# One of the two subtractions that close a batch of S5 output maps goes from GpSimd to VectorE

## The chip, the cores and the metric

The kernel runs on one core of one Trainium2 chip. The metric is the device time of one execution in microseconds (us). The engines are TensorE (PE, with its weight loads as PEld), VectorE (DVE), ScalarE (ACT), GpSimd (POOL) and SyncE (SP), which only issues DMAs here. Each engine works through its own list in order and waits on semaphores for the others.

## The reference, cut to what matters

The program is a two-layer network over 256 context and 1024 latent tokens, width 1024. Layer 0 mixes by S5 (a diagonal complex state space model in 64 groups, 16 channels and 64 states each, both directions) and by RG-LRU; layer 1 by mLSTM. The change lies in S5:

```python
bb_re = co_re[..., None] * b_re - co_im[..., None] * b_im
bb_im = co_re[..., None] * b_im + co_im[..., None] * b_re
...
pw_re, pw_im = pmag * jnp.cos(k * dai), pmag * jnp.sin(k * dai)
...
y = jnp.einsum('btgp,ghp->btgh', sr, c_re) - jnp.einsum('btgp,ghp->btgh', si, c_im)
```

The kernel cuts time into chunks of T = 8 steps. For each group it builds matrices: state maps (inputs of a chunk to its end state: powers of the state factor times B), output maps (state at a chunk's start to outputs: powers times C) and lag matrices (inputs to outputs within a chunk: output maps times B). The product of a power and an entry of C is complex; it is made of three real products and two subtractions.

## The kernel before

One loop builds the matrices, 16 batches of GB = 4 groups, two batches (s = 0 and 1) in each of 8 turns; batch b = 2i + s. The order on each engine is written out by hand.

- GpSimd (L2654 to L2675) makes the output maps. Three products of 640 elements per partition: one into the single temporary `pg1` (L2669), two into the maps `Gv[s]` (L2670, L2671), which signal `pool_g`. Then both parts become `pg1` minus themselves: the real part at L2674, the imaginary part at L2675, which signals `g_ready`. Ahead of a batch it waits for `v_mm` (TensorE has read these maps two batches ago), `g_stored` (their store) and `g_ready` of the batch before, all in program order.
- VectorE (`state_maps`, L2063 to L2065) makes three products of 512 elements for the state maps of the next batch, then (`lag_matrices`) waits for `v_mm` of this one and copies TensorE's lag products out of PSUM: two copies (L2074, L2075), the addition into `vtmp` (L2076), which counts `dve_chain` up by one, and the last addition (L2078, `v_ev`).
- TensorE transposes the state maps by matmuls against the identity, 32 per batch; ahead of the last four it waits for `g_ready`. Then come 32 small matmuls output maps times B (`v_mm`), and 16 matmuls end states (`e_mm`).
- ScalarE copies the transposed maps out (L1437), stores the output maps with a DMA after `g_ready` (L1439), and copies the end states out (L1448).

The groups of four and the two buffers of `Gv` let GpSimd work one batch ahead. Its queue holds only this loop here; the scan that follows it waits for all end states, as do VectorE's scan and TensorE's next stage (RG-LRU), and SyncE fetches TensorE's next weights after the loop's last products.

Of the kernel before, what the change touches and what calls it, by code (L numbers as in the profile page):

```python
# [17 lines left out]
ALU = mybir.AluOpType  # L18
# [14 lines left out]

G, ST, HC = 64, 64, 16
T = 8
NJ = TOK // T
NJC = CTX // T
GB = 4
NB = G // GB
SL = T + 2  # L40
LAG = 2 * T - 1

# [60 lines left out]
def build(nc, A, out):  # L103
    with ExitStack() as ctx:
# [13 lines left out]
        def sem(name):  # L118
            name = lineage(name)[0]
            if name not in sems:  # L120
                sems[name] = ctx.enter_context(nc.semaphore(name))
            return sems[name]

        def past(name, n):

            return sem(name), n + lineage(name)[1]
# [124 lines left out]
        Gv = [g.rearrange("p (g r k h) -> p g r k h", g=GB, r=2, h=HC) for g in Gb]  # L251
# [19 lines left out]
        dcol = W[0:HC, 1984:1984 + G]  # L271
        u_b = u_d.rearrange("k (g h) (s j) -> (k g) (h s) j", h=HC, s=T)
        y_b = y_d.rearrange("k (g h) (t j) -> (k g) t h j", h=HC, t=T)
# [24 lines left out]
        pg1 = rb(3840, 640)  # L298
# [485 lines left out]
        def _(pe):  # L784
# [31 lines left out]
            for k in range(2, DT):  # L816
                c, h = 1 + (k - 2) // 2, 4 * (k % 2)
# [8 lines left out]
            for (c0, n), row in zip(MODC, mod_rows):  # L826
                for b in range(0, n, P):
                    g = 2 * ((c0 + b) // P)
# [29 lines left out]
            for m in range(2, DT):  # L858
                i, s = m // 2, m % 2
# [20 lines left out]
            with pe.Fori(0, NB // 2) as i:  # L880
                for s in range(2):
                    b = 2 * i + s
                    pe.wait_ge(*past(f"x_ready{s}", i + 1))
                    pe.wait_ge(*past("eg_ready", 2 * b))
                    for r in range(2):
                        for g in range(GB):
                            if r == 1 and g == GB - 1:

                                pe.wait_ge(*past(f"g_ready{s}", i + 1))
                                pe.wait_ge(*past("v_mid", b + 1))  # L890
                                pe.wait_ge(*past("v_ev", b))
                            mm(ps[:, r, P * g:P * g + P], X[:, s, g], ident[:, :], 0, 2)
                            last = mm(ps[:, r, P * g:P * g + P], Xw[s][r][:, P * g:P * g + P], (nident, ident)[r][:, :], 1, 2)
                    last.then_inc(sem(f"x_t{s}"), 1)
                    for g in range(GB):
                        for d in range(2):
                            rw = slice(64 * d, 64 * d + 64)
                            for r in range(2):
                                last = mm(ps[0:HC, 6 + d, P * g:P * g + P], BBv[rw, s, r, :, g],
                                          Gv[s][rw, g, r, 2 * d:2 * d + T, :], r, 2)  # L900
                    last.then_inc(sem(f"v_mm{s}"), 1)
                    pe.wait_ge(*past("eg_ready", 2 * b + 2))
                    pe.wait_ge(*past(f"ub_in{s}", 16 * i + 16))
                    pe.wait_ge(*past("wz_a", b))
                    pe.wait_ge(*past("wz_v", b))
                    for r in range(2):
                        for g in range(GB):
                            last = mm(ps[:, 2 + 2 * r + g // 2, NJ * (g % 2):NJ * (g % 2) + NJ], Eg[:, r, g], Ub[:, s, g], 0, 1)
                    last.then_inc(sem(f"e_mm{s}"), 1)
# [4 lines left out]
            with pe.Fori(0, RH) as i:  # L914
# [10 lines left out]
                for u in range(4):  # L925
                    d, s = u // 2, u % 2
# [400 lines left out]
        def _(act):  # L1327
# [104 lines left out]
            def transposed_maps(i, s):  # L1432
                b = 2 * i + s
                act.wait_ge(*past(f"x_t{s}", i + 1))
                act.wait_ge(*past(f"e_mm{1 - s}", i + s))
                for r in range(2):
                    nc.scalar.activation(Eg[:, r].rearrange("p g c -> p (g c)"), ps[:, r], ACT.Copy).then_inc(sem("eg_ready"), 1)  # L1437
                act.wait_ge(*past(f"g_ready{s}", i + 1))
                act.dma_start(g_d[bass.ds(b, 1)].rearrange("b p n -> p (b n)"), Gb[s]).then_inc(sem(f"g_stored{s}"), 16)  # L1439

            def state_inputs(i, s):
# [27 lines left out]
            with act.Fori(0, RH) as i:  # L1469
# [13 lines left out]
                for u in range(4):  # L1483
                    d, s = u // 2, u % 2
# [368 lines left out]
        def _(dve):  # L1853
            V = nc.vector
            link_n = [0]
# [19 lines left out]
            for q in range(24):  # L1875
                t0, n = SEGS[q % 3]
# [164 lines left out]
            dve.wait_ge(*past("s5_tables", 1))  # L2041

            n0 = link_n[0] + 1

            def chained(n):

                dve.wait_ge(*past("dve_chain", n0 + n))

            def state_maps(i, s):
                b = 2 * i + s  # L2050
                gs = bass.ds(GB * b, GB)

                def pw(x):
                    return x[:, :, gs].rearrange("p k g -> p g k").unsqueeze(2).to_broadcast([P, GB, HC, T])

                def bb(x):
                    return x[:, :, gs].rearrange("p h g -> p g h").unsqueeze(3).to_broadcast([P, GB, HC, T])

                def xo(ap):
                    return ap.rearrange("p (g h k) -> p g h k", g=GB, h=HC)  # L2060

                dve.wait_ge(*past(f"x_t{s}", i))
                V.tensor_tensor(xo(X[:, s].rearrange("p g c -> p (g c)")), pw(PWE[:, :, 0]), bb(BBsum), ALU.mult)  # L2063
                V.tensor_tensor(xo(Xw[s][0]), pw(PWEsum), bb(BB[:, 1]), ALU.mult)
                V.tensor_tensor(xo(Xw[s][1]), pw(PWE[:, :, 1]), bb(BB[:, 0]), ALU.mult).then_inc(sem(f"x_ready{s}"), 1)  # L2065

            def lag_matrices(i, s, n):

                b = 2 * i + s
                gs = bass.ds(GB * b, GB)  # L2070
                dve.wait_ge(*past(f"v_mm{s}", i + 1))
                dve.wait_ge(*past("v_stored", 16 * b))
                bank = [ps[0:HC, 6 + d].rearrange("p (g k h) -> p g k h", g=GB, h=HC) for d in range(2)]
                V.tensor_copy(Vs[:, :, 0:T], bank[1])  # L2074
                V.tensor_copy(Vs[:, :, T:LAG], bank[0][:, :, 1:T])  # L2075
                V.tensor_tensor(vtmp, bank[1][:, :, T - 1], Dg[:, gs], ALU.add).then_inc(sem("dve_chain"), 1)  # L2076
                chained(n)
                V.tensor_tensor(Vs[:, :, T - 1], bank[0][:, :, 0], vtmp, ALU.add).then_inc(sem("v_ev"), 1)  # L2078
# [8 lines left out]
            skip_diagonals()  # L2087
            with dve.Fori(0, NB // 2 - 1) as i:
                state_maps(i, 1)
                lag_matrices(i, 0, 2 * i + 1)  # L2090
                state_maps(i + 1, 0)
                lag_matrices(i, 1, 2 * i + 2)
            state_maps(NB // 2 - 1, 1)
            lag_matrices(NB // 2 - 1, 0, NB - 1)
            lag_matrices(NB // 2 - 1, 1, NB)
            assert link_n[0] == n0
            link_n[0] = n0 + NB

            dve.wait_ge(*past("g_stored0", 16 * NB // 2))
            dve.wait_ge(*past("g_stored1", 16 * NB // 2))  # L2100
# [8 lines left out]
            n0, per = link_n[0], 19  # L2109
            with dve.Fori(0, RH) as i:  # L2110
                k, step = [0], [0]
# [196 lines left out]
            n0, per = link_n[0], 6  # L2308
            with dve.Fori(0, MT // 2) as i:
                k = [0]  # L2310
# [108 lines left out]
            n0, per = link_n[0], 16  # L2419
# [215 lines left out]
        def _(pool):  # L2635
            GP = nc.gpsimd
# [15 lines left out]
            with pool.Fori(0, NB // 2) as i:  # L2652
                for s in range(2):
                    gs = bass.ds(GB * (2 * i + s), GB)  # L2654

                    def pw(x):
                        return x[:, :, gs].rearrange("p k g -> p g k").unsqueeze(3).to_broadcast([P, GB, SL, HC])

                    def cc(x):
                        return x[:, :, gs].rearrange("p h g -> p g h").unsqueeze(2).to_broadcast([P, GB, SL, HC])  # L2660

                    def go(ap):
                        return ap.rearrange("p (g k h) -> p g k h", g=GB, h=HC)

                    pool.wait_ge(*past(f"v_mm{s}", i))
                    pool.wait_ge(*past(f"g_stored{s}", 16 * i))
                    pool.wait_ge(*past(f"g_ready{1 - s}", i + s))
                    pool.wait_ge(*past("s5_tables", 1))
                    GP.tensor_tensor(go(pg1), pw(PWFsum), cc(CT[:, 0]), ALU.mult)  # L2669
                    GP.tensor_tensor(Gv[s][:, :, 0], pw(PWF[:, :, 1]), cc(CT[:, 1]), ALU.mult)  # L2670
                    GP.tensor_tensor(Gv[s][:, :, 1], pw(PWF[:, :, 0]), cc(CTsum), ALU.mult).then_inc(sem("pool_g"), 1)  # L2671
                    pool.wait_ge(*past("pool_g", 2 * i + (s + 1)))
                    pool.wait_ge(*past("s5_tables", 1))
                    GP.tensor_tensor(Gv[s][:, :, 0], go(pg1), Gv[s][:, :, 0], ALU.subtract)  # L2674
                    GP.tensor_tensor(Gv[s][:, :, 1], go(pg1), Gv[s][:, :, 1], ALU.subtract).then_inc(sem(f"g_ready{s}"), 1)  # L2675

            pool.wait_ge(*past("wz_a", NB))
# [212 lines left out]
```

## Time and profile before

| | us |
|---|---|
| median of 3 runs | 2797.81 (2794.3 to 2799.94) |
| profiled execution | 2794.9 |
| its span | 2793.3 |

Busy over the whole span: TensorE 2581.1 us (92%), VectorE 1539.9 (55%), ScalarE 828.8 (30%), GpSimd 1006.3 (36%). The loop in question runs from about 196 to 374 us, some 6% of the span. The share of busy time is a mean over stages with different limits, so it's read stage by stage: first the engines' busy time in the stretch, then what each waits for there, then the instructions of one batch in order of time. An engine's idle time counts only where that engine is what the others wait for.

### The profile page before, as it was taken

What the parts mean: (1) busy time and instruction counts of PE and PEld (TensorE: products, weight loads), DVE (VectorE), ACT (ScalarE), POOL (GpSimd) and SP (SyncE); (2) the same over time, 40 slices, a digit from 0 to 9 for tenths busy, and PEclk for the clock granted to TensorE, in tenths of its full rate; (3) what the DMA queues carried; (4) which work ended last, traced back from release to release, by engine and by line L of the source; (5) the groups of instructions that cost most, each with busy time, mean ns of one, the idle gap of its engine ahead of it and who ended that gap; (6) DMA issues with size and microseconds to landing.
All of it is one profiled execution on the core that took longest, in us unless ns stands there. A gap on an engine that the chain in (4) does not pass through costs nothing. (4 is left out here: it accounts for less than half of the span.)

```text
span 2793.3 us, 37588 instructions
## 1 busy us (share of the span) xinstructions
PE 2581.1 (92%) x13299; PEld 1997.4 (72%) x13299; DVE 1539.9 (55%) x2361; ACT 828.8 (30%) x997; POOL 1006.3 (36%) x1163
## 2 busy tenths in 40 slices
PE   7898889989989999899978999998999989999998
PEld 2777754545445657787866887777888989888787
DVE  3677755887874224523236665865555554656510
ACT  2425635263461113302122111213323232332210
POOL 0149967887600000021232434434433433341000
PEclk9999999999999999999989999999999999999999
DMA  7312320101106775431132333454032220314421
GB/s 293 107 64 100 105 72 15 57 30 42 49 30 219 245 240 176 121 141 34 35 94 79 109 128 128 151 213 166 31 113 72 102 75 33 115 40 153 153 91 46
DMA packets 257471, 298.08 MB, mean 107 GB/s; under 512 B 34960, under 2 KB 217528, under 8 KB 256960
## 3 DMA queue, kind: packets, MB, share of 16 engines
q1 hardware_dynamic: 201568, 206.60, 23.2%
q10 hardware_dynamic: 51168, 73.04, 7.3%
q0 software_dynamic: 4608, 16.78, 1.7%
q8 instruction: 75, 1.23, 0.2%
q14 instruction: 52, 0.43, 0.0%
HBM read 203.09 MB, written 93.29 MB: 106 GB/s over the span
## 5 line engine op out<-in xcount | busy, mean ns | idle before, releaser
L135 PE MATMUL ps<-h_full,weights 128*128 128x512 f32 (+1 forms) x1152 | 425.2, 530 | 23.5 <-DMA weights<-in_e_w_in 8.0
L135 PE MATMUL ps<-h_part,in_weight_parts 128*128 128x512 f32 (+1 forms) x1920 | 415.3, 377 | 17.6 <-DVE arena L2340 10.2
L135 PEld LDWEIGHTS ps<-h_part,in_weight_parts 128*128 128x128 f32 x1920 | 339.6, 191 | 89.8 <-issue 18.2
L135 PEld LDWEIGHTS ps<-h_full,weights 128*128 128x128 f32 x1152 | 221.0, 193 | 221.1 <-issue 205.0
L135 PE MATMUL ps<-v_part,p_part 128*128 128x512 f32 x1248 | 296.7, 397 | 0.1
L135 PEld LDWEIGHTS ps<-v_part,p_part 128*128 128x128 f32 x1248 | 235.4, 191 | 49.6 <-issue 0.9
L135 PE MATMUL ps<-q_part,xc_part 128*128 128x256 f32 x1920 | 250.3, 290 | 14.7 <-DVE v_part L2422 10.8
L135 PEld LDWEIGHTS ps<-q_part,xc_part 128*128 128x128 f32 x1920 | 239.8, 196 | 16.3 <-DVE v_part L2422 11.5
L135 PE MATMUL ps<-arena,weights 64*16 64x128 f32 (+2 forms) x896 | 178.9, 395 | 17.0 <-ACT arena L1489 14.4
L1294 PE MATMUL ps<-wo_part,mx_part 128*128 128x512 f32 x768 | 184.0, 400 | 5.2 <-DVE mx_part L2422 4.7
L2761 POOL TENSOR_TENSOR in_weight_parts<-weights,ones 128x1024 fp32r<-128x1024 f32 x32 | 79.8, 2495 | 268.9 <-PE ps L135 136.6
L2842 POOL TENSOR_TENSOR decays<-decays,p_full 128x256 f32<-128x256 f32 (+1 forms) x128 | 150.7, 1178 | 65.9 <-DVE p_full L2529 38.5
L1294 PEld LDWEIGHTS ps<-wo_part,mx_part 128*128 128x128 f32 x768 | 145.4, 191 | 39.9 <-issue 5.0
L135 PEld LDWEIGHTS ps<-arena,weights 64*16 64x16 f32 (+1 forms) x896 | 101.7, 145 | 91.4 <-issue 63.6
L135 PE MATMUL ps<-ao_part,out_weight_parts 128*128 128x512 f32 (+1 forms) x576 | 116.4, 362 | 8.0 <-DVE ao_part L2206 8.0
L135 PE MATMUL ps<-bo_part,out_weight_parts 128*128 128x512 f32 (+1 forms) x576 | 116.3, 362 | 4.4 <-DVE bo_part L2206 4.4
L2254 DVE SCALAR_TENSOR_TENSOR arena<-ps,modulation,arena 128x256 f32 (+3 forms) x32 | 32.7, 1060 | 158.9 <-PE ps L135 158.8
L135 PE MATMUL ps<-y_part,out_weight_parts 128*128 128x512 f32 (+1 forms) x576 | 114.8, 361 | 5.9 <-DVE out_weight_parts L2206 5.9
L135 PEld LDWEIGHTS ps<-ao_part,out_weight_parts 128*128 128x128 f32 x576 | 96.7, 191 | 25.6 <-issue 8.3
L135 PEld LDWEIGHTS ps<-y_part,out_weight_parts 128*128 128x128 f32 x576 | 96.5, 191 | 23.9 <-DVE out_weight_parts L2206 6.0
L135 PEld LDWEIGHTS ps<-bo_part,out_weight_parts 128*128 128x128 f32 x576 | 96.3, 190 | 22.2 <-DVE bo_part L2206 2.7
L135 PE MATMUL ps<-arena 128*128 128x160 f32 (+3 forms) x620 | 100.1, 300 | 6.7 <-ACT arena L1713 3.5
(397 smaller groups left out, 4157.0 us busy)
## 6 DMA issues: line engine op xcount, KB each, us to landing
weights<-in_e_w_in SPq DMA_DIRECT2D x32, 512.0 KB, 4.3
weights<-in_o_w_in SPq DMA_DIRECT2D x32, 512.0 KB, 4.2
s_out_maps<-arena ACTq DMA_DIRECT2D x16, 640.0 KB, 2.9
arena<-s_out_maps SPq DMA_DIRECT2D x16, 640.0 KB, 4.8
ml_xcv<-arena ACTq DMA_DIRECT2D x16, 640.0 KB, 3.0
xc_full<-ml_xcv SPq DMA_DIRECT2D x4, 2560.0 KB, 8.9
xm_tiles<-ml_xm SPq DMA_DIRECT2D x16, 640.0 KB, 3.9
weights<-in_mod_w POOLq DMA_DIRECT2D x17, 512.0 KB, 5.3
```

The costliest lines, as they stand in the source:

```text
L135: return nc.tensor.matmul(o, lhsT, rhs, start=(k == 0), stop=(k == n - 1))
L1294: nc.tensor.matmul(ps[:, 2 * (b % 4) + h], Mbs[x][b % 2][:, k], Wos[w][k][:, BANK * h:BANK * h + BANK], start=(k == 0 and n == 0), stop=Fa ...
L2254: V.scalar_tensor_tensor(out=o, in0=a, scalar=MOD[:, bass.ds(4 * i + (2 * (16 + s) + w), 1)], in1=x, op0=ALU.mult, op1=ALU.add).then_inc(s ...
L2761: GP.tensor_tensor(WXs[s][:, 0], Wv[:, s], ones[:, :].unsqueeze(1).to_broadcast([P, DT, P]), ALU.mult).then_inc(sem("w_high"), 1)
L2842: GP.tensor_tensor(Sp[:, z, s0:s1], Sp[:, z, s0:s1], PR[:, z, o:o + s1 - s0], ALU.add).then_inc(sem("sums"), 1)
```

## The change

The subtraction of the real part (L2674) leaves GpSimd's list. VectorE gets it as `output_map`, between the state maps of the next batch and the lag matrices of this one, after a wait for `pool_g`. It counts `dve_chain` up, so that this counter now rises by two in each batch. TensorE and ScalarE, which waited for `g_ready` alone, wait also for the count that this subtraction gives. GpSimd waits ahead of each batch for a count as well, since `pg1` is read by VectorE now. `S5_LINKS` = 65 is the count at the loop's start.

```diff
@@ TensorE, ahead of the last four transposing matmuls
                                 pe.wait_ge(*past(f"g_ready{s}", i + 1))
+                                pe.wait_ge(*past("dve_chain", S5_LINKS + 4 * i + (2 * s + 1)))
@@ ScalarE, ahead of the store of the output maps
                 act.wait_ge(*past(f"g_ready{s}", i + 1))
+                act.wait_ge(*past("dve_chain", S5_LINKS + 4 * i + (2 * s + 1)))
@@ VectorE
             def chained(n):
 
-                dve.wait_ge(*past("dve_chain", n0 + n))
+                dve.wait_ge(*past("dve_chain", n0 + 2 * n))
+
+            def output_map(i, s):
+                dve.wait_ge(*past("pool_g", 2 * i + (s + 1)))
+                V.tensor_tensor(Gv[s][:, :, 0], pg1.rearrange("p (g k h) -> p g k h", g=GB, h=HC), Gv[s][:, :, 0], ALU.subtract).then_inc(sem("dve_chain"), 1)
@@
             with dve.Fori(0, NB // 2 - 1) as i:
                 state_maps(i, 1)
+                output_map(i, 0)
                 lag_matrices(i, 0, 2 * i + 1)
                 state_maps(i + 1, 0)
+                output_map(i, 1)
                 lag_matrices(i, 1, 2 * i + 2)
             state_maps(NB // 2 - 1, 1)
+            output_map(NB // 2 - 1, 0)
             lag_matrices(NB // 2 - 1, 0, NB - 1)
+            output_map(NB // 2 - 1, 1)
             lag_matrices(NB // 2 - 1, 1, NB)
             assert link_n[0] == n0
-            link_n[0] = n0 + NB
+            link_n[0] = n0 + 2 * NB
@@ GpSimd
                     pool.wait_ge(*past(f"g_ready{1 - s}", i + s))
+                    pool.wait_ge(*past("dve_chain", S5_LINKS + 4 * i + (2 * s)))
                     pool.wait_ge(*past("s5_tables", 1))
@@
-                    GP.tensor_tensor(Gv[s][:, :, 0], go(pg1), Gv[s][:, :, 0], ALU.subtract)
                     GP.tensor_tensor(Gv[s][:, :, 1], go(pg1), Gv[s][:, :, 1], ALU.subtract).then_inc(sem(f"g_ready{s}"), 1)
```

## Rows read from the trace of the kernel before

**Rows 1.** The page: span, and GpSimd's busy tenths in 40 slices
```profile
span 2793.3 us, 37588 instructions
...
POOL 0149967887600000021232434434433433341000
```

**Rows 2.** By stretch: busy us PE, PEld, DVE, ACT, POOL; clock, DMA
```profile
218.00:360.00 142.00, 118.08 (x1135) 109.67 (x1134) 110.92 (x102) 89.19 (x126) 136.68 (x71) 0.97 0.30 103
```

**Rows 3.** Waits from 196 to 366 us: total, times, longest
```profile
DVE weights L2074 <- PE ps L135: 31.0, 13, 4.3
PE ps L135 <- POOL arena L2675: 27.8, 13, 7.0
```

**Rows 4.** Timeline of one batch: start, us, engine, line; idle before in brackets
```profile
243.78 0.68 PE L135 MATMUL ps<-ident,arena 128*128 128x128 f32 x4 [1.81 <-POOL arena L2675]
243.86 2.04 POOL L2669 TENSOR_TENSOR arena<-arena 128x640 f32 x1 [0.33 <-issue]
...
245.87 1.66 POOL L2670 TENSOR_TENSOR arena<-arena 128x640 f32 x1
246.28 2.44 PE L135 MATMUL ps<-weights,arena 128*128 128x160 f32 x16
246.48 0.68 DVE L2074 COPY weights<-ps 16x512 f32<-16x512 f32 x1 [2.08 <-PE ps L135]
...
247.49 1.68 POOL L2671 TENSOR_TENSOR arena<-arena 128x640 f32 x1
247.62 0.20 DVE L2076 TENSOR_TENSOR arena<-ps,weights 16x64 f32<-16x64 f32 x1
...
249.24 2.16 POOL L2674 TENSOR_TENSOR arena<-arena 128x640 f32<-128x640 f32 x1
...
251.36 2.27 POOL L2675 TENSOR_TENSOR arena<-arena 128x640 f32<-128x640 f32 x1
...
252.19 2.31 DVE L2065 TENSOR_TENSOR arena<-arena 128x512 f32 x1
...
253.87 0.46 PE L135 MATMUL ps<-ident,arena 128*128 128x128 f32 x2 [2.03 <-POOL arena L2675]
253.90 2.11 POOL L2669 TENSOR_TENSOR arena<-arena 128x640 f32 x1 [0.27 <-POOL arena L2675]
```

**Rows 5.** Timelines of VectorE and GpSimd: instructions alone, then beside each other
```profile
178.16 0.81 DVE L2035 TENSOR_TENSOR arena<-arena 128x640 f32<-128x640 f32 x1
...
184.59 1.15 DVE L2063 TENSOR_TENSOR arena<-arena 128x512 f32<-128x512 f32 x1 [2.90 <-issue]
...
362.17 1.54 POOL L2675 TENSOR_TENSOR arena<-arena 128x640 f32<-128x640 f32 x1
...
188.08 12.26 POOL L2649 TENSOR_TENSOR h_full<-h_part,h_low 128x1280 f32<-128x1280 f32 x3 [12.06 <-PE ps L135]
...
189.80 14.78 DVE L2085 TENSOR_TENSOR h_full<-h_part,h_low 128x1280 f32<-128x1280 f32 x4 [0.56 <-PE ps L135]
```

**Rows 6.** Timeline and stretches: TensorE after idle times; first and last `vtmp`
```profile
213.37 0.77 PE L135 MATMUL ps<-ident,arena 128*128 128x128 f32 x2 [6.96 <-POOL arena L2675]
...
218.26 0.68 DVE L2074 COPY weights<-ps 16x512 f32<-16x512 f32 x1 [4.26 <-PE ps L135]
...
219.40 0.20 DVE L2076 TENSOR_TENSOR arena<-ps,weights 16x64 f32<-16x64 f32 x1
...
345.00 0.97 PE L135 MATMUL ps<-ident,arena 128*128 128x128 f32 x4 [2.08 <-POOL arena L2675]
...
349.31 0.68 DVE L2074 COPY weights<-ps 16x512 f32<-16x512 f32 x1 [3.69 <-PE ps L135]
...
367.71 0.20 DVE L2076 TENSOR_TENSOR arena<-ps,weights 16x64 f32<-16x64 f32 x1
...
1833.61 1.62 PE L135 MATMUL ps<-h_part,in_weight_parts 128*128 128x512 f32 x3 [4.54 <-DVE arena L2340]
...
1833.60:1835.60 2.00, 1.99 (x5) 1.61 (x6) 2.00 (x2) 0.00 (x0) 0.38 (x1) 0.50 0.00 0
```

More of the change, by code:

```diff
@@ L35 @@
 T = 8
+S5_LINKS = 65
 NJ = TOK // T
@@ L2043, in _ @@
             n0 = link_n[0] + 1
+            assert n0 == S5_LINKS, n0
             def chained(n):
-                dve.wait_ge(*past("dve_chain", n0 + n))
+                dve.wait_ge(*past("dve_chain", n0 + 2 * n))
+            def output_map(i, s):
+                dve.wait_ge(*past("pool_g", 2 * i + (s + 1)))
+                V.tensor_tensor(Gv[s][:, :, 0], pg1.rearrange("p (g k h) -> p g k h", g=GB, h=HC), Gv[s][:, :, 0], ALU.subtract).then_inc(sem("dve_chain"), 1)
             def state_maps(i, s):
```

## The prediction

> **What bounds the kernel now.** I read the page first, then the busy time by stretch, then who waited for whom in the stretch of the change, then one batch instruction by instruction. The page shows GpSimd idle at the start, then nearly full for some 170 us, in slices 3 and 4 of 40 [rows 1]; the change touches only that stretch. The busy times by stretch say which engine bounds it: from 218 to 360 us, GpSimd is busy 136.68 of 142 us, against 118.08 for TensorE and 110.92 for VectorE [rows 2]. The waits agree. TensorE's largest wait there is for the second subtraction (L2675), 27.8 us, and VectorE's is for TensorE, 31.0 us [rows 3]. So the loop runs at GpSimd's pace, and the other two stand still for about 2 us in each batch.
>
> One batch shows the circle [rows 4]. GpSimd's five instructions start at 243.86, 245.87, 247.49, 249.24 and 251.36, and the next batch's first at 253.90: a period of 10.04 us. TensorE starts the last four matmuls of its state maps at 243.78, and VectorE copies the lag products at 246.48, 2.70 us later. VectorE's `vtmp` addition ends at 247.82, and then come the next state maps. TensorE waits again until 253.87. From the end of the first `vtmp` addition, 219.40 + 0.20, to that of the last, 367.71 + 0.20, are 15 intervals and 148.3 us: 9.89 us each [rows 6].
>
> After the loop TensorE (the gates of the RG-LRU), both scans and ScalarE all wait for its last batch, so I take a delay of the loop to reach the end one for one. The bound is 0 if something later had slack, but the scans and TensorE's next weights both start only after the loop's end, so I see no slack to take that value from.
>
> **The change, part by part.** *Removed:* one 128x640 subtraction of GpSimd per batch. It is 2.16 us beside VectorE's work [rows 4]. This alone would bring GpSimd's share from 10.04 to about 7.9 us per batch, and TensorE's 2 us of idle time would go. That gain needs the rest of the circle to stay open.
>
> *Added on VectorE:* the same subtraction, 16 times. The nearest rows bound it: 0.81 us for a 128x640 operation with GpSimd idle, and 14.78 / 4 = 3.70 us for 128x1280, so 1.85 us for 640, with GpSimd working beside it [rows 5]. It starts when GpSimd signals the three products, which is also when GpSimd starts its own subtraction, so I take the crowded value. GpSimd's own is then 12.26 / 3 / 2 = 2.04 us by the row of the same pairing [rows 5]. TensorE waits for both, so the pair costs 2.04 us, with bounds 1.54 (GpSimd alone, [rows 5]) and 0.81 + 1.54 = 2.35 (one after the other).
>
> *Added waits:* this is what decides. The chain counter rises twice in a batch now: once at the subtraction and once at the `vtmp` addition. Before batch b, GpSimd waits for the value 65 + 2b. The subtraction of batch b-1 gives only 65 + 2b - 1; the value waited for is that of the `vtmp` addition of b-1. That addition stands behind TensorE's lag products of b-1, which stand behind both subtractions of b-1. Now GpSimd starts its products right after its last subtraction, while TensorE does the lag products. Afterwards it can't. The circle becomes serial: three products, the subtractions, TensorE, the VectorE copies, and again. Queued behind GpSimd's wait are all of its products, and behind VectorE's wait for the products stand the lag copies and the next state maps. ScalarE's added wait holds the store of the maps and TensorE's is inside the circle already, since TensorE waits for the later of two results that come together. I cost both at nothing: ScalarE's cover is the idle time it has while TensorE waits, and without that cover the price would be one issue of 0.3 us.
>
> The period, from the end of one `vtmp` addition to the next:
> - signal to GpSimd and its loop registers: 0.2 us (estimate; between 253.87 and 253.90 next to nothing, and 251.36 + 2.27 = 253.63 to 253.90 gives 0.27 [rows 4]).
> - three products. Alone they take 1.66 to 1.68 us each, 5.0 in all [rows 4]. But now VectorE's three state maps start at the same moment. A subtraction of GpSimd that is 1.54 us alone is 2.27 us beside the state maps, a factor of 1.47 [rows 4, 5]; 5.0 x 1.47 = 7.35, I take 7.3. The state maps take 2.31 us beside GpSimd and 1.15 alone [rows 4, 5], at most 3 x 2.31 = 6.9 us and the step from `vtmp` to them, so they end together with the products and don't add to them.
> - signal 0.1, and the pair of subtractions 2.0.
> - from GpSimd's end to the end of `vtmp`: 253.87 - 253.63 = 0.25 us to wake TensorE, then 2.70 us to the copies, then 247.82 - 246.48 = 1.34 us: 4.3 us [rows 4].
> - TensorE's clock. After the lag products it has the end states, 2.44 us from 246.28 on, so until 0.9 us behind the `vtmp` addition, and 28 of the 32 transposing matmuls, at most 7 x 0.68 = 4.8 us [rows 4]. It is through by 5.7 and wanted again at 0.2 + 7.3 + 0.1 + 2.0 + 0.25 = 9.85: at least 4.1 us idle in each batch, where it is 2 us now. After an idle time of 4.54 us the rows show a granted clock of 0.50, that is 1.2 of 2.4 GHz, over the next 2 us [rows 6]; the loop's first batch resumed after 6.96 us. There the way from TensorE's start to the copies took 218.26 - 213.37 = 4.89 us and not 2.70 [rows 6]: 2.2 us more. One of the few batches that were slow after only 2.08 us idle took 349.31 - 345.00 = 4.31 us, 1.6 more [rows 6]. I take 1.7; the bounds are 0 and 2.2.
>
> Sum: 0.2 + 7.3 + 0.1 + 2.0 + 4.3 + 1.7 = 15.6 us a batch in place of 9.9. The first batch hardly changes: GpSimd's subtraction ends early and VectorE's state maps run more freely, so the `vtmp` addition ends near 219.7. Fourteen periods of 15.6 are 218.4. In the last batch VectorE has no state maps, so the products take 5.0: 0.2 + 5.0 + 0.1 + 2.0 + 4.3 + 1.7 = 13.3. The last `vtmp` ends at 219.7 + 218.4 + 13.3 = 451.4 us against 367.9 now [rows 6], which is 83.5 us later. The profiled execution took 2794.9 us, 1.6 more than its span; 2794.9 + 83.5 = 2878.4. It lies 2.9 us under the median of the runs, so I give 2881.
>
> **A rule of the Trainium skill.** The two engines slow each other here: 2.31 us against 1.15 on VectorE, and 2.27 against 1.54 on GpSimd [rows 4, 5]. If instead each held the other off for a whole instruction, a product and a state map would take 1.67 + 1.15 = 2.8 us together, three of them 8.4 in place of 7.3, and the subtractions 2.35 in place of 2.0. That is 1.45 us more in each of 14 periods and 0.35 in the last, 20.7 us: 2902. The rows speak mostly against it, since a subtraction of GpSimd and a state map run side by side in about 2.3 us, less than their 1.54 + 1.15 = 2.7 alone. The Trainium skill, SBUF — State Buffer, section "Who interferes with whom", has this rule: a VectorE instruction with two SBUF inputs and a GpSimd instruction that reads SBUF share an exclusive lock, and the loser fully blocks. By that rule the sum would be the one just given.
>
> **The rivals.** *TensorE stays at full clock*: the ready transposes slip later and break up the idle time. The period is 13.9, and 15 x 1.7 = 25.5 us less gives 2855. For it: the batch that resumed at 243.78 after 1.81 us idle kept the clock [rows 4]. Against it: both long idle times of rows 6.
>
> *Whole-instruction blocking*: 2902, above.
>
> *No crowding at all*: 5.0 and 1.54 in place of 7.3 and 2.0 in each period, 2.76 less, 39 us in 14 of them and 0.5 in the last: 2842. Every row of both engines side by side is against it.
>
> *GpSimd runs ahead* is the case on the other side. If the wait lets GpSimd go at VectorE's subtraction and not at `vtmp` (I have miscounted by one), its products lie beside TensorE's lag products as they do now, and the change does what it says. Then VectorE's own circle bounds: 0.45 from `vtmp` to the state maps, 3 x 1.15 = 3.45 alone, 0.81, and 4.3, so 9.0, up to 10.1 where GpSimd's subtraction collides. At 9.5, 15 x 0.4 = 6 us less than now: 2792. It decides in favour of the change below a period of 9.5. For it there is only the chance of a misread count.
>
> **How the numbers follow.** Over 0.2% (5.6 us) is about what a measurement of this kernel can tell from no change. Clock lost, engines sharing: 0.64, with its own range 2866 to 2893 (clock term 1.2 to 2.2, products 7.0 to 7.6). Full clock: 0.12. Blocking: 0.13. No crowding: 0.05. GpSimd ahead: 0.06, half of it faster by over 0.2%. The range reaches from the full clock case to the blocking one, 2850 to 2905, and leaves out some 0.15. Slower 0.94, within 0.2% 0.03, faster 0.03.
>
> **What would show it.** GpSimd busy falls to some 60% of the loop with an idle time of about 4 us before each first product (L2669's place), released by VectorE's `vtmp`; the three products are near 2.4 us and VectorE's state maps all 2.3; the granted clock falls from 0.97 to 0.7 or so in the loop; the last `vtmp` ends near 451 us; the stages behind are unchanged in length. A period near 13.9 with the clock at 1.0 would refute the clock step, products at 1.7 the crowding, and a first product that starts before `vtmp` the whole forecast.

## The result and the profile after

The changed kernel takes 2879.9 us in the median (2875.51 to 2881.17), against 2798.88 for the kernel before on the same chip: a ratio of 1.0297, with a 95% interval of 1.0284 to 1.0310. One of the four runs of the kernel before took 6574.69 us; it counts in the 2798.88, but not in the ratio, which compares runs in the fast state alone. The forecast was 2881. The profiled execution has a span of 2879.5 us, 86.2 more than before.

First who waits for whom, from 196 to 455 us: total, times, the longest.

```profile
POOL arena L2682 <- DVE arena L2084: 107.7, 15, 7.4
...
DVE weights L2082 <- PE ps L136: 81.0, 16, 6.5
PE ps L136 <- DVE arena L2055: 79.6, 14, 7.6
```

The lines are the new ones: L2682 is GpSimd's first product (L2669 before), L2084 the `vtmp` addition (L2076), L2055 VectorE's subtraction, L2071 to L2073 the state maps, L2082 the first lag copy. GpSimd, which waited for no other engine, now stands 107.7 / 15 = 7.2 us in each batch ahead of its first product, for `vtmp`. VectorE's wait has grown from 31.0 to 81.0 us and TensorE's from 27.8 to 79.6 [rows 3]. The busy time by stretch has the same columns as [rows 2]:

```profile
218.00:440.00 222.00, 143.97 (x1130) 123.00 (x1125) 146.55 (x112) 88.58 (x126) 120.01 (x56) 0.81 0.20 67
```

GpSimd is busy 120.01 / 222 = 54% of the time, 96% before, and no other engine is near full: the mark of a circle that passes from one engine to the next. The granted clock is 0.81 where it was 0.97 [rows 2]. One batch in order of time, from one `vtmp` addition to the next:

```profile
299.87 0.20 DVE L2084 TENSOR_TENSOR arena<-ps,weights 16x64 f32<-16x64 f32 x1
...
300.35 1.67 POOL L2682 TENSOR_TENSOR arena<-arena 128x640 f32 x1 [6.98 <-DVE arena L2084]
300.70 2.18 DVE L2071 TENSOR_TENSOR arena<-arena 128x512 f32 x1 [0.39 <-issue]
...
301.97 2.41 POOL L2683 TENSOR_TENSOR arena<-arena 128x640 f32 x1
...
302.81 2.42 DVE L2072 TENSOR_TENSOR arena<-arena 128x512 f32 x1
...
304.34 2.37 POOL L2684 TENSOR_TENSOR arena<-arena 128x640 f32 x1
305.16 2.40 DVE L2073 TENSOR_TENSOR arena<-arena 128x512 f32 x1
306.79 2.12 POOL L2687 TENSOR_TENSOR arena<-arena 128x640 f32<-128x640 f32 x1
307.49 2.10 DVE L2055 TENSOR_TENSOR arena<-arena 128x640 f32<-128x640 f32 x1
309.83 0.77 PE L136 MATMUL ps<-ident,arena 128*128 128x128 f32 x2 [5.77 <-DVE arena L2055]
...
310.96 3.61 PE L136 MATMUL ps<-arena,weights 64*16 64x128 f32 x32
...
314.72 0.68 DVE L2082 COPY weights<-ps 16x512 f32<-16x512 f32 x1 [5.13 <-PE ps L136]
...
315.86 0.20 DVE L2084 TENSOR_TENSOR arena<-ps,weights 16x64 f32<-16x64 f32 x1
```

From 300.07 to 316.06 us is a period of 15.99. It is 7.42 us to the start of VectorE's subtraction, 2.10 for it, 0.24 to wake TensorE, 4.89 until the copies and 1.34 for them. TensorE stood idle for 5.77 us before, and its lag products take 3.61 us in place of the 1.96 that they need at full clock. Compare [rows 4], where GpSimd's first product starts 0.1 us after TensorE and runs beside its lag products; here it starts after the copies of them.

### The profile page after: what moved, and what is told of

The parts are those of the page before. It is cut to its first block and busy times, and to the rows that moved or that the text cites. A ratio compares the mean times of both kernels' runs of the same rounds, so it can differ in the third digit from the quotient of the medians.

```text
span 2879.5 us, 37651 instructions
## 1 busy us (share of the span) xinstructions
PE 2607.4 (91%) x13299; PEld 2009.4 (70%) x13299; DVE 1579.5 (55%) x2377; ACT 828.2 (29%) x997; POOL 978.0 (34%) x1147
## 5 line engine op out<-in xcount | busy, mean ns | idle before, releaser
L136 PE MATMUL ps<-arena,weights 64*16 64x128 f32 (+2 forms) x896 | 201.5, 459 | 17.9 <-ACT arena L1492 14.4
L136 PEld LDWEIGHTS ps<-arena,weights 64*16 64x16 f32 (+1 forms) x896 | 110.6, 159 | 105.4 <-issue 68.8
L136 PE MATMUL ps<-ident,arena 128*128 128x128 f32 (+1 forms) x336 | 64.1, 303 | 92.1 <-DVE arena L2055 79.6
L136 PEld LDWEIGHTS ps<-ident,arena 128*128 128x128 f32 x336 | 52.2, 211 | 95.0 <-issue 95.0
```

Source lines behind the costliest of these rows:

```text
L136: return nc.tensor.matmul(o, lhsT, rhs, start=(k == 0), stop=(k == n - 1))
```

## Experiments

All compare with the kernel before on the same chip, which took 2794.46 us in the median beside the first four and 2792.78 beside the last two. The first four ask three questions: is it the wait, what is the clock's part, and how do VectorE and GpSimd share.

**The wait at the subtraction.** One number of the change is altered, so that `pg1` is still protected, but by the count of the subtraction itself.

```diff
-                    pool.wait_ge(*past("dve_chain", S5_LINKS + 4 * i + (2 * s)))
+                    pool.wait_ge(*past("dve_chain", S5_LINKS - 1 + 4 * i + (2 * s)))
```

> The changed kernel, with one number altered: ahead of batch b GpSimd waits for the count that VectorE's subtraction of batch b-1 gives (64 + 2b), no longer for that of the vtmp addition (65 + 2b). Theory (the serial circle through that wait is the cost): GpSimd's products lie beside TensorE's lag products again, the period falls from 15.6 us to 10.1 or 10.2, TensorE's idle time to about 2 us, the granted clock of the loop goes back above 0.9, and the time is 2797 to 2803 us. Rival (VectorE's added 2.1 us and the crowding of both engines are the cost, the wait comes beside them): the period stays above 14, 2860 to 2880 us.

Measured: 2795.7 us, a ratio of 1.0002 (0.9992 to 1.0011). That is 1.3 us under the range that I expected; the kernel before was faster beside this run, too, than in its first runs (2794.46 against 2797.81 us). The whole loss was that one count. VectorE does the same extra work as in the change, and the waits added to TensorE and ScalarE are still there, so neither explains the loss. The timelines of VectorE, TensorE and GpSimd:

```profile
303.48 0.81 DVE L2055 TENSOR_TENSOR arena<-arena 128x640 f32<-128x640 f32 x1
307.23 0.68 DVE L2082 COPY weights<-ps 16x512 f32<-16x512 f32 x1 [2.95 <-PE ps L136]
...
313.52 0.81 DVE L2055 TENSOR_TENSOR arena<-arena 128x640 f32<-128x640 f32 x1
```
```profile
304.52 0.68 PE L136 MATMUL ps<-ident,arena 128*128 128x128 f32 x4 [1.99 <-DVE arena L2055]
```
```profile
304.56 1.67 POOL L2682 TENSOR_TENSOR arena<-arena 128x640 f32 x1 [2.86 <-DVE arena L2055]
306.20 1.67 POOL L2683 TENSOR_TENSOR arena<-arena 128x640 f32 x1
307.84 1.67 POOL L2684 TENSOR_TENSOR arena<-arena 128x640 f32 x1
309.58 2.17 POOL L2687 TENSOR_TENSOR arena<-arena 128x640 f32<-128x640 f32 x1
```

The products lie in the time in which VectorE waits 2.95 us for TensorE and then copies out of PSUM, and each takes 1.67 us, as alone. The subtraction on VectorE takes 0.81 us. The period is 313.52 - 303.48 = 10.04 us, what it was: GpSimd is relieved by 2.2 us, but now it stands idle for 2.86 us for VectorE's subtraction, and TensorE for 1.99. The bound has only moved: the circle is now VectorE's subtraction, TensorE's lag products, the copies and the state maps.

**The wait alone**, in the kernel before, with both subtractions on GpSimd.

```diff
                     pool.wait_ge(*past(f"g_ready{1 - s}", i + s))
+                    pool.wait_ge(*past("dve_chain", 65 + 2 * i + s))
```

> The kernel before, with both subtractions on GpSimd, and only the wait added: ahead of batch b GpSimd waits for the vtmp addition of batch b-1. Theory (the wait closes the circle whoever subtracts): products 6.6, first subtraction until 8.9 after the last state map, second 1.5, wake 0.2, TensorE at half clock 4.9, copies 1.3: a period of 16.5 to 16.8 us and 2895 to 2905 us, slower than the change itself. Rival (the wait costs only together with VectorE's subtraction): the products hide in the slack that TensorE and VectorE have now, 2798 to 2815 us.

Measured: 2895.03 us, a ratio of 1.0357 (1.0340 to 1.0375). The wait without the change costs more than the change. So moving the subtraction gained something within the slow circle: by the two ratios 0.0060, some 17 us or 1 us a batch. The last state map and GpSimd's two subtractions here:

```profile
309.32 2.40 DVE L2065 TENSOR_TENSOR arena<-arena 128x512 f32 x1
```
```profile
310.94 2.13 POOL L2675 TENSOR_TENSOR arena<-arena 128x640 f32<-128x640 f32 x1
313.03 1.52 POOL L2676 TENSOR_TENSOR arena<-arena 128x640 f32<-128x640 f32 x1
```

From the end of the last state map, 311.72 us, both subtractions take until 314.55, 2.83 us. In the changed kernel it is 307.56 to 309.59, 2.03 us. Most of the gain is thus that one of them lasts 0.81 us alone on VectorE, where it lasts 1.52 on GpSimd.

**TensorE kept busy** in its idle time, by repeating transposes of the same batch.

```diff
                             if r == 1 and g == GB - 1:
+                                for rr, gg in 2 * [(0, 0), (0, 1), (0, 2), (0, 3)] + [(1, 0), (1, 1), (1, 2)]:
+                                    mm(ps[:, rr, P * gg:P * gg + P], X[:, s, gg], ident[:, :], 0, 2)
+                                    mm(ps[:, rr, P * gg:P * gg + P], Xw[s][rr][:, P * gg:P * gg + P], (nident, ident)[rr][:, :], 1, 2)
```

> The changed kernel, with TensorE's idle time in each batch filled: ahead of its wait for the subtractions it repeats transposes of the same batch (all seven groups but the last once more, the four of the first part a second time), which give the same values and last about 4.9 us of the 5.1 to 5.8 it is idle. Theory (the idle time costs the clock, and that 2.2 us a batch): the granted clock of the loop is near 1.0, from TensorE's start to the copies it takes 2.7 us and not 4.9, the period is 13.8 and the time 2845 to 2850 us. Rival (the lag products are slow for another reason, such as the engines' crowding): 2880 us or more.

Measured: 2851.81 us, a ratio of 1.0205 (1.0188 to 1.0222), 2 us above the range that I expected; 11 repeated pairs of matmuls in each batch made the changed kernel 28 us faster by the medians, 26 by the ratios. In the busy time by stretch the clock stands at 1.00, and TensorE, after 0.94 us idle, needs 313.91 - 311.20 = 2.71 us to the copies:

```profile
218.00:340.00 122.00, 113.64 (x1080) 109.34 (x1081) 95.10 (x69) 56.56 (x79) 77.22 (x36) 1.00 0.21 72
```
```profile
311.20 0.68 PE L136 MATMUL ps<-ident,arena 128*128 128x128 f32 x4 [0.94 <-DVE arena L2057]
```
```profile
313.91 0.68 DVE L2084 COPY weights<-ps 16x512 f32<-16x512 f32 x1 [2.98 <-PE ps L136]
```

The first `vtmp` addition and that of the last batch but one are 14 periods apart, 194.91 us or 13.9 each:

```profile
217.70 0.20 DVE L2086 TENSOR_TENSOR arena<-ps,weights 16x64 f32<-16x64 f32 x1
...
412.61 0.20 DVE L2086 TENSOR_TENSOR arena<-ps,weights 16x64 f32<-16x64 f32 x1
```

So the loss of 0.0297, some 83 us, has two parts: 0.0092 or 26 us are the clock that the idle time cost, and the other 57 the circle itself.

**State maps in halves.** Each product of 512 elements becomes two of 256, with the rest as in the change.

```diff
-                V.tensor_tensor(xo(Xw[s][0]), pw(PWEsum), bb(BB[:, 1]), ALU.mult)
...
+                    for q in range(2):
+                        last = V.tensor_tensor(o[:, 2 * q:2 * q + 2], p_[:, 2 * q:2 * q + 2], b_[:, 2 * q:2 * q + 2], ALU.mult)
```

> The changed kernel, with each of VectorE's three state map products cut into two of 256 elements. It tells how VectorE and GpSimd share. Theory A (each holds the other off for a whole instruction, turn by turn): a half beside GpSimd still lasts 1.9 to 2.1 us, since it waits for a whole instruction of GpSimd, GpSimd's products last 2.0 in place of 2.4, GpSimd is through before VectorE, and the subtractions end about 0.9 us later than now: some 2893 us. Theory B (both are merely slowed while they overlap): a half lasts 1.2 us, six of them 7.2 as three whole ones do now, GpSimd's products stay at 2.4, and the time stays at 2880 to 2883 us.

Measured: 2890.39 us, a ratio of 1.0340 (1.0323 to 1.0357), above the change by 10.5 us in the medians and 0.0043 or 12 us in the ratios. A half takes 1.84 us in the median, a little under the 1.9 to 2.1 of theory A and far above the 1.2 of theory B, and 0.59 at the least (the view by line gives minimum, median and maximum in ns). GpSimd's products take 1.94 and 1.91 us in place of 2.41 and 2.37:

```profile
L2075 DVE TENSOR_TENSOR arena<-arena x80: 593/1840/2078, 184.3 to 435.7; 128x256 f32 x70, 128x256 f32<-128x256 f32 x10
```
```profile
300.00 1.67 POOL L2685 TENSOR_TENSOR arena<-arena 128x640 f32 x1 [8.41 <-DVE arena L2087]
301.63 1.94 POOL L2686 TENSOR_TENSOR arena<-arena 128x640 f32 x1
303.53 1.91 POOL L2687 TENSOR_TENSOR arena<-arena 128x640 f32 x1
305.52 1.67 POOL L2690 TENSOR_TENSOR arena<-arena 128x640 f32<-128x640 f32 x1
```
```profile
300.37 8.26 DVE L2075 TENSOR_TENSOR arena<-arena 128x256 f32 x6 [0.39 <-issue]
308.56 0.80 DVE L2055 TENSOR_TENSOR arena<-arena 128x640 f32<-128x640 f32 x1
```

Half the work does not take half the time beside GpSimd, and the products gain nearly what a half instruction is shorter (0.47 us of 1.15 - 0.59 = 0.56). The two engines take turns, a whole instruction each. With that in mind the batch of the changed kernel can be read again: the products and state maps start in turn, 0.8 us or 1.5 to 1.6 us apart (301.97, 302.81, 304.34, 305.16, 306.79), and each lasts until the other's turn and its own are over.

The time, 3 us from theory A's 2893, is no evidence for it, though. The loop is hardly longer than in the changed kernel: its last `vtmp` addition starts at 456.06 us against 455.44, and 14 periods take 222.66 us against 221.46, 0.1 us a batch more where theory A had 0.9. The six halves do take 8.26 us, 1.4 more than three whole products. But GpSimd's subtraction is over at 307.19, so VectorE's at 308.56 takes 0.80 us, 1.3 less than in the change. Nearly all of the 10 us arises behind the loop, in the stage with the scans, where VectorE stood idle ahead of an instruction of its scan three times. Its waits from 460 to 900 us, in the changed kernel and here:

```profile
DVE s_scan_tmp L2139 <- issue: 3.8, 3, 1.3
```
```profile
DVE s_scan_tmp L2139 <- issue: 13.3, 3, 4.7
```

No run shows why these idle times grew; that the sum met theory A's time is luck.

**Subtraction first.** The last two use what the first four showed. With the wait of the first experiment, VectorE subtracts for its batch ahead of the next state maps, and those then lie beside TensorE's lag products.

```diff
-                state_maps(i, 1)
                 output_map(i, 0)
+                state_maps(i, 1)
                 lag_matrices(i, 0, 2 * i + 1)
-                state_maps(i + 1, 0)
                 output_map(i, 1)
+                state_maps(i + 1, 0)
                 lag_matrices(i, 1, 2 * i + 2)
```

> The changed kernel with GpSimd's wait at the subtraction of the batch before (64 + 2b), as in e1, and VectorE's order altered: it subtracts for batch b first, then makes the state maps of batch b+1, then the lag matrices of b, so that TensorE's lag products lie beside the state maps. Theory (every link of the circle is known): from the subtraction on, VectorE has three state maps beside GpSimd's products, 5.9 us, the copies 1.5, and the next subtraction beside GpSimd's, so a period of 8.8 us; TensorE's transposes wait for the state maps and make it 9.1. 15 x 0.8 us less than before: 2780 to 2788 us, clock kept. Rival (the state maps now lie wholly beside the products, as in the slow case, and what the order gives the crowding takes): 9.9 us a batch or more, 2794 to 2800 us or above.

Measured: 2782.16 us against 2792.78, a ratio of 0.9960 (0.9946 to 0.9973). It is faster than both kernels. The busy time by stretch:

```profile
218.00:350.00 132.00, 116.50 (x1124) 106.40 (x1123) 129.58 (x112) 90.60 (x128) 121.41 (x57) 1.00 0.33 109
```

VectorE is busy 129.58 of 132 us and waits for nobody to speak of. The first and the last `vtmp` addition:

```profile
215.60 0.20 DVE L2084 TENSOR_TENSOR arena<-ps,weights 16x64 f32<-16x64 f32 x1
...
354.92 0.20 DVE L2084 TENSOR_TENSOR arena<-ps,weights 16x64 f32<-16x64 f32 x1
```

They are 139.3 us apart, 139.3 / 15 = 9.29 us a batch, 0.2 more than I worked out and 0.6 less than before. The first comes 3.8 us sooner too [rows 6].

**Subtraction first, with the change's wait.**

```diff
-                    pool.wait_ge(*past("dve_chain", S5_LINKS - 1 + 4 * i + (2 * s)))
+                    pool.wait_ge(*past("dve_chain", S5_LINKS + 4 * i + (2 * s)))
```

> e5 with GpSimd's wait as in the change, for the vtmp addition of the batch before (65 + 2b). Theory (the wait alone closes the circle, whatever the order): from a subtraction on, state maps with GpSimd idle 3.3 us, TensorE at half clock 5.1, copies 1.3, then the products alone 5.0 and the two subtractions 2.1: 13.8 us a batch, 2850 to 2862 us. Rival (VectorE's order is what matters): within 6 us of e5.

Measured: 2839.99 us, a ratio of 1.0171 (1.0156 to 1.0187). The wait costs 2839.99 - 2782.16 = 57.8 us here, so the order is no remedy for it. The time lies 10 us under the lower end of what I expected. The mean period is (412.91 - 215.73) / 15 = 13.15 us where I had 13.8, and the term that was too large is TensorE's way from its start to the copies, for which I had 5.1 us. After idle times of 3.0 to 3.8 us (5.6 ahead of the first batch) it took 4.3 us in most batches, as from 315.56, and 2.70 and 2.62 us, as at full clock, in two of the 16; the first of these two starts at 303.70.

```profile
303.70 0.68 PE L136 MATMUL ps<-ident,arena 128*128 128x128 f32 x4 [3.23 <-POOL arena L2687]
315.56 0.46 PE L136 MATMUL ps<-ident,arena 128*128 128x128 f32 x2 [3.79 <-POOL arena L2687]
```
```profile
306.40 0.68 DVE L2082 COPY weights<-ps 16x512 f32<-16x512 f32 x1 [0.18 <-PE ps L136]
...
319.87 0.68 DVE L2082 COPY weights<-ps 16x512 f32<-16x512 f32 x1 [1.81 <-PE ps L136]
```

## Why the prediction held, and where its steps were off

**The step that decides** held: the wait is for `vtmp`, not for the subtraction, and makes the circle serial. The first experiment takes the loss away by that count alone, the second makes it with the wait alone. The step that failed in its mechanism is the crowding: I had the two engines slow each other by a factor, and they take turns.

**The terms.** In the batch shown above the way to VectorE's subtraction took 7.42 us (I had 0.2 + 7.3 + 0.1 = 7.6), the pair of subtractions 2.10 (2.0), wake and copies 0.24 + 1.34, and TensorE 4.89 (2.70 + 1.7 = 4.4). The sum is 15.99 against 15.6; over the 14 full periods, 221.18 to 442.64 us, the mean is 15.8.

- *Products and state maps.* The total was near, but I had the wrong engine last. GpSimd's products were through at 306.71, 6.6 us after `vtmp`, since the first of them ran undisturbed at 1.67 us; VectorE's state maps ended at 307.56. I had written that they end with the products and add nothing. They set the start of the subtraction, and GpSimd's own had begun 0.7 us before it. The factor 1.47 had put the end of the products 7.5 us behind `vtmp`, 0.9 too late, and the state maps, which I had priced at nothing beyond them, ended just there: two errors that cancel, so the good total is luck. The pair's 2.0 us was right in size only: behind the last state map came the rest of GpSimd's subtraction and then VectorE's, 2.03 us in all.
- *The clock* was mis-sized: I took 1.7 us of a possible 2.2, and in this batch it was 4.89 - 2.70 = 2.2; over the 14 full periods TensorE's way to the copies took 4.06 to 4.89 us, 4.7 in the mean. With the clock kept, the period of the third experiment is 13.9 us, 1.9 less than the mean here.
- *The first batch.* "Hardly changes" failed. GpSimd's new wait asks for the count 65 in batch 0 too, and that is what VectorE's `skip_diagonals` gives. GpSimd's first product started at 205.56 and not at 200.30, and the first `vtmp` addition ended at 221.18, not 219.7. I had followed the wait only from batch 1 on. In the first experiment, where the count asked for is 64, it is 219.74.
- *The last batch* took 13.0 us (13.3).
- *The delay reaches the end.* The last `vtmp` addition ends at 455.64 us, 87.7 later than before; the span grew by 86.2.

```profile
205.56 1.67 POOL L2682 TENSOR_TENSOR arena<-arena 128x640 f32 x1 [4.18 <-DVE weights L2034]
```
```profile
220.98 0.20 DVE L2084 TENSOR_TENSOR arena<-ps,weights 16x64 f32<-16x64 f32 x1
...
442.44 0.20 DVE L2084 TENSOR_TENSOR arena<-ps,weights 16x64 f32<-16x64 f32 x1
...
455.44 0.20 DVE L2084 TENSOR_TENSOR arena<-ps,weights 16x64 f32<-16x64 f32 x1
```

Summed, the last `vtmp` addition is 455.64 - 451.4 = 4.2 us later than I worked out. That the median came out 1.1 us under the forecast is partly luck: 1.5 us of the delay did not reach the end of the span, and I had added 2.9 us because the profiled execution of the kernel before lay that much under its median, where that of the changed kernel, at 2881.17 us, lies 1.3 above.

**The rivals.** *Whole-instruction blocking* was the right mechanism, and I set it aside for its price. I had added the two lengths alone, 1.67 + 1.15 = 2.8 us for a product and a state map, and took the shorter 2.3 us of the rows for proof of a milder sharing. The turns take 304.34 - 301.97 = 2.37 us, so some 0.45 us of the two lengths alone lies under the other engine's turn. With 2.4 in place of 2.8 three turns take 7.2 us and not 8.4, and this rival comes to the time of my first case. The Trainium skill, SBUF — State Buffer, section "Who interferes with whom", says that the loser of the shared ports blocks fully, for the whole instruction; the half-size run agrees with it, by its 1.84 us for an instruction that takes 0.59 alone. Blocked fully, a pair would last 2.8 us by the lengths alone; the trace has 2.37, and that is what counts here.

*Full clock* is what the third experiment made by force: 2852 (I had 2855). *GpSimd ahead* was priced at 2792 with a period of 9.5, from 9.0 to 10.1; the run that makes it so came out at 10.04 and no gain. The mean of two bounds was too kind: GpSimd's subtraction does collide with the state maps (2.17 us, and 2.31 for the map beside it).

**What I said the profile would show.** The products near 2.4 held for two of three. GpSimd's busy share I gave as 60% and it was 54%. Its idle time I gave as 4 us and it was 7.2: I forgot that it spans the wake, TensorE's 4.9 us and the copies. The clock I gave as 0.7 and it was 0.81.

## What to carry to other kernels

When work moves between engines, the wait that protects a shared temporary deserves more care than the work: a counter that several steps raise makes it easy to wait one step too late, and one step too late here put three engines in series and cost 3%. Follow each new wait to what must have happened before it, in batch 0 too, and ask whether that already contains the waiter's own last result. Once an engine is relieved, look for the next circle: the moved subtraction paid only when VectorE's order was turned as well.

## What the runs showed of the hardware

Elementwise instructions of VectorE and GpSimd with two inputs in SBUF each take turns here, and the recorded length of each includes its wait: a 128x512 product of 1.15 us alone is recorded with 2.4, a 128x256 one of 0.59 with 1.84. VectorE's copies out of PSUM did not hold GpSimd's products off: these took 1.67 us beside them. Cutting instructions smaller on one side gives the other side the time, though the loop gained nothing by it here. Matmuls that the result does not need can pay: 11 pairs a batch, with the same values written again, gave back 26 to 28 us through the granted clock.
